# GpSimd sums and gates two attention heads at once, on 128 partitions instead of twice 64

## Chip, cores and metric

One core of a Trainium2 chip. The metric is the device time of one execution in microseconds, median of the runs shown. Engines by the profile's names: PE is TensorE, ACT ScalarE, DVE VectorE, POOL GpSimd, SP the engine that issues most transfers.

## What is computed

Four transformer layers run one after the other on 1024 tokens of width 1024: two of a first kind, two of a second. Each has an attention of eight heads of width 64 whose output is multiplied by a gate, and then an output projection. Cut to what matters here:

```python
# first kind, twice: not causal, eight query heads on two key/value heads
p  = softmax(q @ k.T)                      # per head, 1024 x 1024
ob = p @ v
yb = ob * silu(bg)
y  = concatenate([ya, yb]) @ w_out         # ya: another attention, not touched here

# second kind, twice: causal, with a top-k mask, eight heads on one key/value head
y_b = silu(z_b) * sparse_attention(q, k, val, q_idx, k_idx, w_idx)
y_a = silu(z_a) * u * (w_spatial @ v + b)  # its last two passes run on GpSimd inside the attention
y   = concatenate([y_a, y_b]) @ w_out
```

The gate values `silu(...)` lie in the tile `y` before the attention ends, laid out features by tokens: one chunk of 128 partitions holds two heads of 64 features each. The attention's output is multiplied into them in place.

## The kernel before, in words

`heads_phase` (from line 785) is the attention of eight heads. It is called four times: as `b_` in the two layers of the first kind (`first_layer`, line 1957), and as `x_` in the two of the second kind (`second_layer`, line 2673), where it is causal. The trace's span has the `b_` phases at about 504 to 708 us and 1280 to 1490 us, the `x_` phases at about 1995 to 2151 us and 2656 to 2818 us.

A phase has NB = 64 rows: a row b is one tile of 128 queries of one head against all keys (causal: the keys up to its tile, so 1024 down to 128 columns, longest first). Two heads make a pair, and rows of the two heads of a pair alternate. Every engine runs the same loop over steps g, from -5 to 78, and its instructions are issued in the order of that loop:

- PE `scores` (L1175) at step g-1, for rows g and g+1 together; it waits until DVE has read the scores before (`shifted`).
- DVE `shift` (L1034) takes row g out of PSUM with its maximum; ACT `exponent` (L970) follows in step g; DVE `invert` (L1042) gives the reciprocal of row g-1's sum at step g.
- POOL scales row g-1 by it at step g (L1098, "the scaling", counted by `normed`).
- Four rows of one head are a block n (NSB = 16 blocks, n even is the first head of the pair and n odd the second). PE `turn` (L1136) transposes the scaled rows of block n from step 4n+8 on, and waits for `normed` at max(rows_in(n)) + 1: for an even n this is row 4n+6, scaled at step 4n+7, one step ahead; for an odd n it is row 4n+3, scaled four steps ahead. ACT (L964) and DVE (L1017) split the transposed tile into a high and a low part, and PE multiplies both with the values (L1153, L1154) into PSUM bank 7. A transpose reuses the bank of the third one before it.
- `close(n)` at step 4n+13: ACT copies the upper and lower half of bank 7 into the 64 rows of `o_hi` and `o_lo` that belong to the head (L938, L941; `o_read`), then POOL adds them (L1070, `o_sum`) and multiplies the sum into `y` (L1075, `y_done`). POOL waits for its own sum before it multiplies, and for its product before it goes on.

In the `x_` phases POOL also has sixteen passes of the other mixer, `add_bias` (L1080) and `gate` (L1085) in turn. They stand at the steps at which rows are short: 27 to 32, 43 to 48 and 59 to 62, each behind that step's scaling and behind a `close` that falls on the same step. The closes at steps 29, 45 and 61 are those of the blocks 4, 8 and 12.

The last ACT copies of a phase (block 15) are issued inside `closing_phase` (line 1529), the output projection, behind its first chunk; its fifth chunk (k == 4, the first that the attention has written) waits for all products of POOL (`seam.y_done`, line 1684). ACT splits each chunk and its weights (L1685, L1690), DVE makes the low parts (L1776, L1779), PE multiplies (L1859). SP loads the weights of the later chunks once the last attention product is done (`seam.pv_done`).

What sets the order around the change is this loop of steps, written out by hand, and the counts of the semaphores named here; no planner is involved.

Of the kernel before, what the change touches and what calls it, by code (L numbers as in the profile page):

```python
# [16 lines left out]
ALU = mybir.AluOpType  # L17
# [10 lines left out]
BANK = 512  # L28
# [6 lines left out]
HD = 64  # L35
# [749 lines left out]
def heads_phase(nc, env, tag, groups, queries, group_of, y_of, bias=None, load=(), ahead=(), gating=(), host=None):  # L785
# [8 lines left out]
    QB, RING, SLOTS, NS = 4, 16, 4, 4  # L794
    NP = len(group_of)
    NB, NSB, NG = 2 * T * NP, 4 * NP, len(groups)
    TURN, READ = 8, 13
# [5 lines left out]
    def pair_of(n):  # L803
        return n // 4

    def half_of(n):
        return 1 - n // 2 % 2 if causal else n // 2 % 2
# [46 lines left out]
    with ExitStack() as c:  # L854
# [60 lines left out]
        with Phase(nc, joins=host.ph if host else None, continued=True) as ph:  # L915
# [17 lines left out]
            def close(act, n):  # L933
                rows = slice((n % 2) * HD, (n % 2 + 1) * HD)
                act.wait_ge(pv_done, last_rank[n])
                if n >= 1:
                    act.wait_ge(o_sum, n)
                nc.scalar.activation(o_hi[rows, :], ps[0:HD, 7, :], ACT.Copy).then_inc(o_read, 1)  # L938
                if n >= 1:
                    act.wait_ge(y_done, n)  # L940
                nc.scalar.activation(o_lo[rows, :], ps[HD:2 * HD, 7, :], ACT.Copy).then_inc(o_read, 1)  # L941

            @ph.block.scalar
# [120 lines left out]
            @ph.block.gpsimd  # L1064
            def _(pool):
                def close(n):
                    rows = slice((n % 2) * HD, (n % 2 + 1) * HD)
                    pool.wait_ge(o_read, 2 * n + 2)
                    pool.wait_ge(normed, min(QB * n + READ, NB))
                    nc.gpsimd.tensor_tensor(o_lo[rows, :], o_lo[rows, :], o_hi[rows, :], ALU.add).then_inc(o_sum, 1)  # L1070
                    pool.wait_ge(o_sum, n + 1)
                    y = y_of(2 * pair_of(n) + n % 2, half_of(n))
                    if n == 0 and load:
                        pool.wait_ge(y_in, 16 * len(load))
                    nc.gpsimd.tensor_tensor(y, y, o_lo[rows, :], ALU.mult).then_inc(y_done, 1)  # L1075
                    pool.wait_ge(y_done, n + 1)

                def add_bias(z):
                    total, added, _ = gating[z]
                    nc.gpsimd.tensor_tensor(total, total, added, ALU.add).then_inc(biased, 1)  # L1080

                def gate(z):
                    total, _, y = gating[z]
                    pool.wait_ge(biased, z + 1)
                    nc.gpsimd.tensor_tensor(y, y, total, ALU.mult).then_inc(mixed, 1)  # L1085

                short = [g for g in range(2 * T + 1, NB) if query_tile(g - 1) < 3]
                passes = {short[i]: i for i in range(2 * len(gating))}

                before = steps[2](pool)  # L1090
                for _ in range(alone):
                    next(before)
                for g in range(START, END + 1):
                    next(before, None)
                    if 1 <= g <= NB:
                        b = g - 1
                        pool.wait_ge(recip, b + 1)
                        nc.gpsimd.tensor_scalar(prob(b), prob(b), rr[:, b % NS:b % NS + 1], 0.5, ALU.mult,  # L1098
                                                ALU.mult).then_inc(normed, 1)
                    n = (g - READ) // QB  # L1100
                    if (g - READ) % QB == 0 and 0 <= n < NSB:
                        close(n)
                    if g in passes:
                        (gate if passes[g] % 2 else add_bias)(passes[g] // 2)
# [424 lines left out]
def closing_phase(nc, a, env, source, w_out, x_from, x_to, hh, hl, late, free, post, following, opened, early, mod, seam):  # L1529
# [15 lines left out]
    with ExitStack() as c:  # L1545
# [16 lines left out]
        with Phase(nc, joins=seam.ph) as ph:  # L1562
# [69 lines left out]
            def _(act):  # L1632
# [45 lines left out]
                for k in range(K):  # L1678
                    if k == K - O:
                        act.wait_ge(w_lo, O)  # L1680
                    if k == 1:
                        seam.read_last(act)
                    if k == 4:
                        act.wait_ge(seam.y_done, 4 * seam.pairs)
                    nc.scalar.activation(by_tile(hh[:, k, :]), source(k), ACT.Copy).then_inc(src_hi, 1)  # L1685
                    if k < O:
                        act.wait_ge(opened[k][1], 16)
                    else:
                        act.wait_ge(w_in[(k - O) % R], 16 * ((k - O) // R + 1))
                    nc.scalar.activation(wh[:, k, :], raw_of(k), ACT.Copy).then_inc(w_hi, 1)  # L1690
# [266 lines left out]
def first_layer(nc, a, env, l, hs, hh, hl, early, x_from, x_to):  # L1957
    following = ExitStack()
    with ExitStack() as outer:
# [23 lines left out]
        def w_out(k):  # L1983
# [3 lines left out]
        seam = heads_phase(nc, env, "b_", [(bkv[:, :, i * HD:(i + 1) * HD], bkv[:, :, P + i * HD:P + (i + 1) * HD])  # L1987
                                    for i in range(2)],
                    lambda p: bq[:, :, p * P:(p + 1) * P], [0, 0, 1, 1],
                    lambda h, half: y_b[(h % 2) * HD:(h % 2 + 1) * HD, h // 2, half * BANK:(half + 1) * BANK],  # L1990
                    load=[(y_b[:, n // 2, n % 2 * BANK:(n % 2 + 1) * BANK], env["gates"][1, n]) for n in range(8)],
                    ahead=opening, host=host)
        rs.close()
# [679 lines left out]
def second_layer(nc, a, env, l, hs, hh, hl, early, x_to):  # L2673
    following = ExitStack()
    with ExitStack() as outer:
# [30 lines left out]
        def w_out(k):  # L2706
# [2 lines left out]
        opening = opening_rows(nc, rs, w_out)  # L2709
        seam = heads_phase(nc, env, "x_", [(kv[:, :, 0:HD], kv[:, :, HD:2 * HD])],  # L2710
                    lambda p: q[:, :, p * P:(p + 1) * P], [0] * (B_HEADS // 2),
                    lambda h, half: y[(h % 2) * HD:(h % 2 + 1) * HD, 4 + h // 2, half * BANK:(half + 1) * BANK],
                    bias=lambda qb: masks[:, mask_at(qb):mask_at(qb + 1)], ahead=opening,
                    gating=[(v[:, 4 * h:4 * h + 4, p * P:(p + 1) * P], bs[:, p, :].unsqueeze(1).broadcast_to([P, 4, P]),
                             y[:, p, h * BANK:(h + 1) * BANK].rearrange("p (c t) -> p c t", t=P))
# [59 lines left out]
```

## Time and profile before

| | |
|---|---|
| median of 3 runs | 2925.27 us (2922.64 to 2927.72) |
| profiled execution, its own time | 2926.21 us |
| its span | 2923.8 us (2.4 us of its time lie around the span) |
| PE busy | 2597.6 us, 89% of the span |
| DVE busy | 2016.8 us, 69% |
| ACT busy | 1560.8 us, 53% |
| POOL busy | 1163.6 us, 40%, in 987 instructions |
| POOL in the sums and products (L1070, L1075), all phases | 128 instructions |
| mean granted PE clock | 0.957 |

A share of busy time is an average over stages that have different limits, so the table does not say what POOL's work costs. The rows further down are read stage by stage: in what stretch an engine is waited for, by whom, and for how long. Times in them are microseconds from the start of the span.

### The profile page before, as it was taken

The page shows a single profiled execution, that of the slowest core. Times are in us where ns is not written, and L with a number is a line of the kernel's source. Part 1 is how long each engine was busy: PE and PEld are TensorE (multiplying, and loading weights), DVE is VectorE, ACT ScalarE, POOL GpSimd, SP SyncE. Part 2 cuts the span into 40 slices and gives each one's busy share as a digit, 9 for nine tenths or more (in the row PEclk, how much of TensorE's full clock was granted, in tenths as well). Part 3 has the DMA queues.
Part 4 walks back from the last instruction along what each step waited for, and adds up shares of the span by engine and source line. Part 5 has one row for each costly group of instructions (what it writes and reads, how often), then busy time and mean ns, then how long its engine had stood idle before and what let it go on. Part 6 is the DMA issues. An engine that isn't in the chain of part 4 may idle for free. (4 is left out here: it accounts for less than half of the span.)

```text
span 2923.8 us, 41240 instructions
## 1 busy us (share of the span) xinstructions
PE 2597.6 (89%) x13904; PEld 2064.3 (71%) x13904; DVE 2016.8 (69%) x4296; ACT 1560.8 (53%) x3019; POOL 1163.6 (40%) x987
## 2 busy tenths in 40 slices
PE   6999798999999997989998988996889888996887
PEld 4888666677878885657776776785677675775666
DVE  4473496798445627858965449997767449997766
ACT  4222376788422216748853237665845227674851
POOL 0100387564101006855621005973832004982841
PEclk9999999999999999989999999998999899998999
DMA  4443210101334421001032101110032201110022
GB/s 131 125 155 105 88 35 15 44 1 54 120 97 142 132 60 52 29 8 45 1 135 81 49 21 33 44 48 15 1 137 80 61 23 30 44 40 26 1 94 87
DMA packets 84606, 181.91 MB, mean 62 GB/s; under 512 B 12553, under 2 KB 19721, under 8 KB 84361
## 3 DMA queue, kind: packets, MB, share of 16 engines
q1 hardware_dynamic: 67980, 150.69, 16.1%
q10 hardware_dynamic: 16416, 28.61, 3.3%
q8 instruction: 110, 1.80, 0.3%
q14 instruction: 100, 0.81, 0.1%
HBM read 149.87 MB, written 33.33 MB: 63 GB/s over the span
## 5 line engine op out<-in xcount | busy, mean ns | idle before, releaser
L1418 POOL TENSOR_SCALAR a_prob<-a_prob,a_ratio 128x1024 f32<-128x1024 f32 x64 | 71.9, 1124 | 438.0 <-DVE a_ratio L1376 438.0
L2352 DVE TENSOR_SCALAR_CACHE_REDUCE select_rows<-masks,select_cuts 128x1024 bf16<-128x1024 int16 (+7 forms) x264 | 232.2, 882 | 0.2
L1859 PE MATMUL ps<-o_w_hi,hh 128*128 128x512 f32 x512 | 208.7, 408 | 9.8 <-DVE o_w_lo L1779 9.8
L1859 PE MATMUL ps<-o_w_lo,hh 128*128 128x512 f32 x512 | 204.1, 399 | 0.0
L1859 PE MATMUL ps<-o_w_hi,hl 128*128 128x512 f32 x512 | 204.1, 399 | 0.0
L1835 POOL TENSOR_TENSOR o_rstd<-o_rstd,nhalf 128x1 f32<-128x1 f32 x56 | 46.7, 833 | 376.6 <-DVE o_rstd L1716 220.9
L1098 POOL TENSOR_SCALAR b_prob<-b_prob,a_guest_small 128x1024 f32<-128x1024 f32 x128 | 144.1, 1126 | 129.6 <-DVE a_guest_small L1042 126.9
L1365 DVE CUSTOM_DVE_ANT_0 a_prob<-ps,a_bias 128x1024 f32<-128x1024 f32 x128 | 151.8, 1221 | 52.2 <-PE ps L1491 34.4
L1034 DVE CUSTOM_DVE_ANT_1 b_prob<-ps,a_guest_small 128x1024 f32<-128x1024 f32 x128 | 156.1, 1219 | 33.3 <-PE ps L1175 33.3
L1017 DVE TENSOR_TENSOR a_attn_t_lo<-ps,a_attn_t_hi 128x512 fp32r<-128x512 f32 x256 | 163.7, 680 | 14.2 <-ACT a_attn_t_hi L964 13.7
L2527 PE MATMUL ps<-hh,w_hi 128*128 128x512 f32 x384 | 152.4, 397 | 13.4 <-POOL w_lo L2490 8.4
L970 ACT ACTIVATE b_prob<-b_prob,a_guest_small 128x1024 f32<-128x1024 f32 x128 | 147.5, 1153 | 31.1 <-DVE a_guest_small L1034 30.6
L781 PE MATMUL ps<-hh,w_first 128*128 128x512 f32 x512 | 160.2, 389 | 0.0
L1421 POOL TENSOR_TENSOR a_prob<-a_prob 128x1024 f32<-128x1024 f32 x64 | 157.5, 2461 | 5.3
L1327 ACT ACTIVATE a_prob<-a_prob,a_neg_max 128x1024 f32<-128x1024 f32 x128 | 146.3, 1150 | 23.5 <-DVE a_neg_max L1365 22.9
L964 ACT ACTIVATE a_attn_t_hi<-ps 128x512 fp32r<-128x512 f32 x256 | 139.3, 598 | 35.9 <-PE ps L1136 34.9
L2527 PE MATMUL ps<-hh,w_lo 128*128 128x512 f32 x384 | 150.3, 391 | 0.0
L2527 PE MATMUL ps<-hl,w_hi 128*128 128x512 f32 x384 | 150.2, 391 | 0.0
L589 ACT ACTIVATE w_first<-w_early 128x512 fp32r<-128x512 f32 (+1 forms) x54 | 32.3, 600 | 210.5 <-PE ps L781 200.4
L1136 PE MATMUL ps<-ident,b_prob 128*128 128x128 f32 x1024 | 138.7, 277 | 3.4 <-DVE b_key_stack L1009 1.9
L1136 PEld LDWEIGHTS ps<-ident,b_prob 128*128 128x128 f32 x1024 | 115.3, 141 | 34.3 <-DVE a_attn_t_lo L1017 17.7
L1098 POOL TENSOR_SCALAR x_prob<-x_prob,x_recip 128x896 f32<-128x896 f32 (+7 forms) x128 | 95.3, 748 | 101.6 <-DVE x_recip L1042 99.3
(393 smaller groups left out, 8050.4 us busy)
## 6 DMA issues: line engine op xcount, KB each, us to landing
w_early<-in_w_in SPq DMA_DIRECT2D x108, 256.0 KB, 2.8
ada_w<-in_w_ada ACTq DMA_DIRECT2D x96, 256.0 KB, 2.8
w_raw<-in_w_in SPq DMA_DIRECT2D x78, 256.0 KB, 2.8
ak<-gates SPq DMA_DIRECT2D x32, 256.0 KB, 3.0
xcur<-aq SPq DMA_DIRECT2D x16, 512.0 KB, 4.5
y<-xcur SPq DMA_DIRECT2D x16, 512.0 KB, 3.8
a_bias<-bias_tiles SPq DMA_DIRECT2D x8, 960.0 KB, 4.9
bq<-in_w_out SPq DMA_DIRECT2D x12, 512.0 KB, 3.7
```

The costliest lines, as they stand in the source:

```text
L781: mm = nc.tensor.matmul(o, lhs, rhs, start=(k == 0 and i == 0), stop=(k == K - 1 and i == 2))
L970: nc.scalar.activation(prob(g), prob(g), ACT.Exp, bias=nm[:, g % NS:g % NS + 1], scale=-1.0, accum_out=sums[:, g % NS:g % NS + 1]).then_in ...
L1017: nc.vector.tensor_tensor(atl[:, kk % SLOTS, lo:], ps[:, bank(e), lo:], ath[:, kk % SLOTS, lo:].bitcast(F32), ALU.subtract).then_inc(tl_do ...
L1034: nc.vector.tensor_tensor_reduce(out=row_view(prob(g), g), in0=score_view(g), in1=added, scale=-1.0, scalar=3.0e38, op0=ALU.add, op1=ALU.m ...
L1098: nc.gpsimd.tensor_scalar(prob(b), prob(b), rr[:, b % NS:b % NS + 1], 0.5, ALU.mult, ALU.mult).then_inc(normed, 1)
L1136: mm = nc.tensor.transpose(ps[:, bank(e), i * P:(i + 1) * P], prob(rows_in(n)[i])[:, j * P:(j + 1) * P], ident[:, :])
L1327: nc.scalar.activation(row, row, ACT.Exp, bias=nm[:, g % NS, m:m + 1], scale=-1.0, accum_out=out).then_inc(exped, 1)
L1365: nc.vector.tensor_tensor_reduce(out=row, in0=scores_of(g, m), in1=bias, scale=-1.0, scalar=3.0e38, op0=ALU.add, op1=ALU.min, accum_out=nm ...
L1421: nc.gpsimd.tensor_tensor(row0(g), row0(g), row1(g), ALU.add).then_inc(combined, 1)
L1859: mm = nc.tensor.matmul(o, lhs, rhs, start=(k == 0 and i == 0), stop=(k == K - 1 and i == 2))
L2352: spare_free[z] = mark(nc.vector.tensor_scalar(spare[:, z, 0:(qb + 1) * P], values, against, None, op, ALU.add, accum_out=column(count_of, ...
L2527: mm = nc.tensor.matmul(ps[:, b, :], lhs, rhs, start=(k == 0 and i == 0), stop=(k == K - 1 and i == 2))
```

## The change

POOL closes only the odd blocks, and each close takes both heads of the pair: the sum and the product run on all 128 partitions of `o_lo`, `o_hi` and the chunk of `y`, for one half of the tokens. ACT's copies stay as they are, one pair for each block. Since both heads share one pass, `o_sum` and `y_done` count pairs of blocks: ACT's waits are halved, and so is the one of the closing phase. `y_of` gives the chunk of a pair instead of the half chunk of a head. In the `b_` phases the wait for the loaded gates moves from block 0 to block 1.

```diff
             def close(act, n):
                 rows = slice((n % 2) * HD, (n % 2 + 1) * HD)
                 act.wait_ge(pv_done, last_rank[n])
-                if n >= 1:
-                    act.wait_ge(o_sum, n)
+                if n >= 2:
+                    act.wait_ge(o_sum, n // 2)
                 nc.scalar.activation(o_hi[rows, :], ps[0:HD, 7, :], ACT.Copy).then_inc(o_read, 1)
-                if n >= 1:
-                    act.wait_ge(y_done, n)
+                if n >= 2:
+                    act.wait_ge(y_done, n // 2)
                 nc.scalar.activation(o_lo[rows, :], ps[HD:2 * HD, 7, :], ACT.Copy).then_inc(o_read, 1)
...
                 def close(n):
-                    rows = slice((n % 2) * HD, (n % 2 + 1) * HD)
                     pool.wait_ge(o_read, 2 * n + 2)
                     pool.wait_ge(normed, min(QB * n + READ, NB))
-                    nc.gpsimd.tensor_tensor(o_lo[rows, :], o_lo[rows, :], o_hi[rows, :], ALU.add).then_inc(o_sum, 1)
-                    pool.wait_ge(o_sum, n + 1)
-                    y = y_of(2 * pair_of(n) + n % 2, half_of(n))
-                    if n == 0 and load:
+                    nc.gpsimd.tensor_tensor(o_lo[:, :], o_lo[:, :], o_hi[:, :], ALU.add).then_inc(o_sum, 1)
+                    pool.wait_ge(o_sum, n // 2 + 1)
+                    y = y_of(pair_of(n), half_of(n))
+                    if n == 1 and load:
                         pool.wait_ge(y_in, 16 * len(load))
-                    nc.gpsimd.tensor_tensor(y, y, o_lo[rows, :], ALU.mult).then_inc(y_done, 1)
-                    pool.wait_ge(y_done, n + 1)
+                    nc.gpsimd.tensor_tensor(y, y, o_lo[:, :], ALU.mult).then_inc(y_done, 1)
+                    pool.wait_ge(y_done, n // 2 + 1)
...
-                    if (g - READ) % QB == 0 and 0 <= n < NSB:
+                    if (g - READ) % QB == 0 and 0 <= n < NSB and n % 2:
                         close(n)
...
                     if k == 4:
-                        act.wait_ge(seam.y_done, 4 * seam.pairs)
+                        act.wait_ge(seam.y_done, 2 * seam.pairs)
...
-                    lambda h, half: y_b[(h % 2) * HD:(h % 2 + 1) * HD, h // 2, half * BANK:(half + 1) * BANK],
+                    lambda p, half: y_b[:, p, half * BANK:(half + 1) * BANK],
...
-                    lambda h, half: y[(h % 2) * HD:(h % 2 + 1) * HD, 4 + h // 2, half * BANK:(half + 1) * BANK],
+                    lambda p, half: y[:, 4 + p, half * BANK:(half + 1) * BANK],
```

## Rows read from the trace of the kernel before

**Rows 1.** Waits of PE over the whole span: us in total, times, longest us

```profile
PE ps L1136 <- POOL x_prob L1098: 4.2, 4, 1.8
```

**Rows 2.** Group of instructions on POOL, by shape: count, busy us, mean ns, idle before

```profile
L1080 POOL TENSOR_TENSOR v<-v,s_b 128x512 f32<-128x512 f32 x16 | 20.6, 1290 | 0.5
```

**Rows 3.** Windows: length, busy of PE, PEld, DVE, ACT, POOL, PE clock, DMA share, GB/s

```profile
1320.00:1464.00 144.00, 139.62 (x934) 106.99 (x933) 128.78 (x258) 128.58 (x235) 88.13 (x75) 1.00 0.04 16
```

**Rows 4.** Timeline of POOL, second x_ phase, steps 61 to 64

```profile
2794.61 0.48 POOL L1098 TENSOR_SCALAR x_prob<-x_prob,x_recip 128x256 f32<-128x256 f32 x1
2795.78 1.29 POOL L1070 TENSOR_TENSOR x_o_lo<-x_o_lo,x_o_hi 64x512 f32<-64x512 f32 x1 [0.69 <-ACT x_o_lo L941]
2797.15 1.27 POOL L1075 TENSOR_TENSOR y<-y,x_o_lo 64x512 f32<-64x512 f32 x1
2798.50 1.29 POOL L1080 TENSOR_TENSOR v<-v,s_b 128x512 f32<-128x512 f32 x1
2799.76 0.48 POOL L1098 TENSOR_SCALAR x_prob<-x_prob,x_recip 128x256 f32<-128x256 f32 x1
2800.20 1.27 POOL L1085 TENSOR_TENSOR y<-y,v 128x512 f32<-128x512 f32 x1
2801.44 0.72 POOL L1098 TENSOR_SCALAR x_prob<-x_prob,x_recip 128x128 f32<-128x128 f32 x2
```

**Rows 5.** Timeline of DVE and PE beside it, same steps

```profile
2796.22 0.16 DVE L1042 RECIPROCAL x_recip<-x_sums 128x1 f32<-128x1 f32 x1 [0.57 <-ACT x_prob L970]
...
2798.26 0.16 DVE L1042 RECIPROCAL x_recip<-x_sums 128x1 f32<-128x1 f32 x1
...
2799.88 0.34 PE L1154 MATMUL ps<-x_attn_t_lo,x_values 128*128 128x384 f32 x1
...
2801.97 0.63 PE L1136 MATMUL ps<-ident,x_prob 128*128 128x128 f32 x4 [1.75 <-POOL x_prob L1098]
```

**Rows 6.** Timeline of PE, the same steps of the first x_ phase

```profile
2133.66 0.33 PE L1154 MATMUL ps<-x_attn_t_lo,x_values 128*128 128x384 f32 x1
...
2135.75 0.63 PE L1136 MATMUL ps<-ident,x_prob 128*128 128x128 f32 x4 [1.76 <-POOL x_prob L1098]
```

**Rows 7.** Timeline of PE, end of pair 0 (steps 15 to 17)

```profile
2696.46 1.67 PE L1175 MATMUL ps<-x_key_stack,x_query_stack 64*128 64x512 f32 x12
...
2699.25 0.60 PE L1136 MATMUL ps<-ident,x_prob 128*128 128x128 f32 x4
...
2701.20 1.49 PE L1175 MATMUL ps<-x_key_stack,x_query_stack 64*128 64x448 f32 x12 [0.66 <-DVE x_neg_max L1034]
```

**Rows 8.** Timeline of PE, end of pair 1 (steps 31 to 33)

```profile
2730.99 1.67 PE L1175 MATMUL ps<-x_key_stack,x_query_stack 64*128 64x512 f32 x12
...
2734.00 0.63 PE L1136 MATMUL ps<-ident,x_prob 128*128 128x128 f32 x4
...
2735.73 1.49 PE L1175 MATMUL ps<-x_key_stack,x_query_stack 64*128 64x448 f32 x12 [0.66 <-DVE x_neg_max L1034]
```

**Rows 9.** Timeline of POOL, DVE and ACT where the second x_ phase meets its projection

```profile
2818.08 2.15 POOL L1075 TENSOR_TENSOR y<-y,x_o_lo 64x512 f32<-64x512 f32 x1
...
2819.01 2.30 DVE L1779 TENSOR_TENSOR o_w_lo<-o_raw,o_w_hi 128x1024 fp32r<-128x1024 f32 x1
...
2822.31 1.05 ACT L1685 ACTIVATE hh<-y 128x1024 fp32r<-128x1024 f32 x1
2822.36 1.21 DVE L1779 TENSOR_TENSOR o_w_lo<-closing_rows,o_w_hi 128x1024 fp32r<-128x1024 f32 x1
```

**Rows 10.** Windows, columns of rows 3: second x_ tail, its projection's start, the first's

```profile
2804.00:2814.00 10.00, 8.35 (x28) 6.28 (x28) 3.24 (x7) 4.96 (x11) 5.08 (x4) 0.50 0.00 1
2818.00:2822.00 4.00, 4.00 (x13) 3.15 (x12) 4.00 (x3) 4.00 (x5) 2.15 (x1) 0.63 1.03 405
...
2149.00:2155.00 6.00, 5.38 (x13) 4.25 (x14) 5.11 (x4) 5.97 (x8) 3.43 (x2) 0.50 1.01 397
```

**Rows 11.** Chain that ended last: start us, us, what

```profile
2816.95 88.94 PE ps L1859 x384
```

## The prediction

> **What bounds the kernel now.** I read the waits of PE first, since PE is the busiest engine: POOL's arithmetic can only cost time where somebody waits for it. Over the whole span PE waits for POOL's scaling in an attention phase four times, 4.2 us together, the longest 1.8 us, all of them in the `x_` phases [rows 1]. That is the first measure of what can be won. DVE and ACT show no wait for POOL in these phases: the scaled rows are needed back only four steps later.
>
> Then stage by stage. In the `b_` phases PE is busy for 139.62 of 144 us at full clock, with POOL busy for 88.13 [rows 3]: PE is the bound there, and the reader should see that POOL has 56 us to spare. The `x_` phases are different, because POOL has the sixteen passes of the other mixer, and these stand at the steps where rows are short and steps last least. The timeline of POOL at steps 61 to 64 shows a chain without a gap: scaling of row 60, sum, product, `add_bias`, scaling of row 61, `gate`, then rows 62 and 63 [rows 4]. PE finished what it had with a product that began at 2799.88, and then sat until 2801.97 for row 62, which `turn` of block 14 needs [rows 5]. The first `x_` phase has the same wait, 1.76 us [rows 6]. These two are 3.5 of the 4.2 us.
>
> **The change, part by part.**
>
> *Removed: the POOL passes of the even blocks.* 8 blocks in each of 4 phases, 2 instructions each: 64 of 128 instructions go. One pass lasts 1.27 to 1.29 us; from the start of a sum to the start of what follows its product it is 2798.50 - 2795.78 = 2.72 us [rows 4]. So POOL is freed of 32 x 2.72 = 87 us, nearly all of it beside other work. What of this lies on a path is counted next.
>
> *The `b_` phases: 0.* A close holds back one or two scalings, then POOL waits for DVE again; with POOL busy 61% of the time and PE 97% [rows 3], what hides the passes is PE's own work. If that cover were gone, at most the 32 closes' worth would count, but nothing in rows 1 asks for it.
>
> *The `x_` phases, step 61 (block 12).* The removed close is exactly the one in front of this stall. I rebuild POOL's chain without it. Row 60's scaling ends at 2795.09. `add_bias` follows and takes 1.26 us to the next start: 2796.35; row 61's reciprocal is ready at 2796.38, so scaling 61 starts about 2796.5 (readers of a reciprocal start some 0.1 to 0.2 behind it) and the `gate` at 2797.0, to 2798.2 [rows 4, 5]. Row 62's reciprocal ends at 2798.42 [rows 5], so its scaling runs about 2798.6 to 2799.0. PE has work until then: it starts its last product at 2799.88, and a transpose behind such a product follows 0.17 us later where nothing holds it (that spacing is also what lies between the end of pair 0's last product and the transpose at 2699.25, which stands at +2.79 in its pattern [rows 7]). So PE goes on at 2800.05 instead of 2801.97: **1.92 us**, with POOL ahead by almost 1 us. The first phase gives 2135.75 - 2133.66 - 0.17 = **1.92 us** as well [rows 6]. What comes behind (the last transposes, copies and products of blocks 14 and 15) waits only for itself, and the output projection and its transfers start from the last product, so I take it that all of it moves forward. Bounds: the recorded waits alone, 1.75 and 1.76, less about 0.4 where the low parts of the split are late next, so 1.3 a phase from below; and the whole removed 2.72 us from above, if more than PE's own stall was in it.
>
> *The `x_` phases, steps 29 and 45 (blocks 4 and 8): 0.* Here too a close and the passes make one chain, and the transpose of the next block comes late: it starts 3.01 us after the scores in pair 1 (2734.00 - 2730.99), 2.79 us in pair 0, where there are no passes (2699.25 - 2696.46). But the next scores start after 4.74 us in both (2735.73 - 2730.99 and 2701.20 - 2696.46) [rows 7, 8]. They wait for DVE to empty the scores before them, and that hides the 0.22 us. At the end of the last pair there are no more scores, which is why the same delay shows only there. Bounds: nothing, and 0.22 x 4 = 0.9 us.
>
> *The other even closes of the `x_` phases (steps 13, 21, 37, 53, 69): 0.* The one at step 53 has the rest of rows 1, (4.2 - 3.5) / 2 = 0.35 us a phase. Its cover is ACT, which is in the middle of an exponential when the transposes come. Bounds: 0 and 0.7 us in all.
>
> *Made wider: the passes of the odd blocks.* 64 instructions go from 64 to 128 partitions. POOL's pass of the same kind on 128x512 lasts 1290 ns in the mean [rows 2], against 1.29 and 1.27 us on 64x512 [rows 4]: 64 x 0.02 = 1.3 us at most on POOL, none of it waited for. Hence 0.
>
> *Moved: the even head's gating, one block later (four steps), and the waits.* ACT's copies now wait for the pair before, which POOL has closed three or four steps earlier; before, it was the block before, four steps earlier. No new instruction and no transfer is issued, SP's and ACT's queues keep their order, and POOL's queue loses waits. The gates' load is waited for four steps later, nothing. At the seam the last product (block 15) keeps its place. It ends at 2820.23 and its reader, ACT's fifth chunk, starts at 2822.31 [rows 9]: 2.1 us of cover, and both move together.
>
> A rule is to be weighed here. In rows 9 the last product takes 2.15 us instead of 1.27, and DVE's subtraction of two SBUF tensors 2.30 instead of 1.21: they meet in each of the four seams. If they shared a path in proportion to rows, a product on 128 partitions would cost DVE its 1.1 us a second time, 4.4 us in four seams. Read to the end, the rows speak for taking turns: the product ends at 2820.23, and DVE is done 1.1 us after that, one undisturbed subtraction. The Trainium skill, "SBUF — State Buffer", section "Who interferes with whom", says it as a rule: the port pair that both engines use is locked for a whole instruction and not shared. By that rule the seams cost nothing more; by proportional sharing the sum would be 4.4 us worse.
>
> **The sum.** 2 x 1.92 = 3.84 us less. Against the profiled execution's own time (2926.21, span 2923.8 and 2.4 around it) this is 2922.4. That execution stands 0.94 us above the median, so from the median 2925.27 I get **2921.4**, or -0.13%. A measurement of this kernel can tell about 0.2%, 5.9 us, from no change: the forecast lies within it.
>
> **The rivals.**
> - *PE's clock stays up in the tail (17%).* In the second phase PE ran at 0.50 from 2804 to 2814 [rows 10], its level of 1.2 GHz, soon behind the idle stretch that the change takes away. Without the stall that tail may keep 2.4 GHz. Its 8.35 us of PE work would halve, which gives 0 us back if none of it is on the path and 4.2 if all is; I take half, 2.1, so 2919.3. Against it: the tails have other idle stretches, and PE was slow behind them too.
> - *Another wait takes the stall's place (13%).* The bank of a transpose is freed by DVE's subtraction, and blocks 14 and 15 are a chain of single small instructions. If that chain, not POOL, sets the end, some 1 us is left of 3.84: 2924.3. For it: everything behind 2802 waits on something. Against: DVE and ACT have nothing to do during the stall.
> - *The low clock moves onto the projection (9%); this one ends slower.* PE's fall came in the tail, where latency rules; the start of the first projection had 6 us at 0.50 with 13 products, 0.46 us each, against 88.94 / 384 = 0.23 us each over the second [rows 10, 11]. That is 3.0 us lost; the second, at 0.63 over 4 us, spent 3 us at the low level and lost about 1.5. If the shift in time puts 10 us, as long as the low stretch of the tail, on each projection, each loses 5.0: 10.0 - 4.5 - 3.84 = +1.7, 2926.9. It decides once the projections lose 1.9 us more apiece.
> - *The wide product blocks DVE for longer (3%)*: 4.4 - 3.8 = +0.6, 2925.9; spoken against above.
> - *Each close on the chain was real time (3%).* Three per `x_` phase stand before passes: 6 x 2.72 = 16.3 us, 2909. Against it, the equal 4.74 us of rows 7 and 8.
> - That the change does not do what it says I rule out: the count of passes follows from the loop.
>
> **How the numbers follow.** The forecast has 55%. Its own range, from 1.3 to 2.72 us a phase, is 2919.8 to 2922.7, and the median moves by a good 1 us between sets of runs. The range 2917.0 to 2926.5 takes in the clock rival, the next wait and the port; the chain rival and most of the other clock rival are left out. Faster by over 0.2% means below 2919.4: a good half of the clock-up rival, the chain rival, and a little noise of the forecast, 0.15. Slower by over 0.2%, above 2931.1, needs the low clock at its worst: 0.03. The rest, 0.82, is within.
>
> **What would show it.** POOL has 923 instructions, and 64 sums and products on 128x512 at about 1.28 us. PE's wait for POOL at step 64 is gone in both `x_` phases and the transpose follows 0.17 us behind the product. From scores to scores at the pairs' ends it is still 4.74 us. The `b_` phases keep their length. The last product and DVE's subtraction still take about 2.15 and 2.3 us. The prediction is wrong if the `b_` phases shorten, if the tail behind 2802 takes as much longer as the stall gave, or if the projections lose more at the low clock.

## The result and the profile after

The changed kernel took 2914.08 us (median of 5 runs, 2911.96 to 2917.51) against 2923.36 us for the kernel before beside it: a ratio of 0.9969, 95% interval 0.9959 to 0.9980. A second comparison (label e9_after_again) gave 2910.48 against 2921.36, 0.9968 (0.9956 to 0.9981). So the change takes off about 9 to 11 us, with an interval that reaches from 5.6 to 12.9 us. The forecast was 3.8 us less, 2921.4, and its range ended at 2917.0. The sign was right and the size was not. Part of the distance to 2921.4 is the base: the forecast was taken from a median of 2925.27 us over three runs, and over the five runs beside the changed kernel the kernel before stands at 2923.36, 1.9 us lower.

The first lines of the page after; in the table of before POOL had 1163.6 us in 987 instructions, PE 2597.6 us:

```profile
span 2913.3 us, 41118 instructions
...
PE 2593.8 (89%) x13904; PEld 2063.4 (71%) x13904; DVE 2016.9 (69%) x4296; ACT 1560.9 (54%) x3019; POOL 1083.9 (37%) x923
```

POOL's 64 sums and products, by line and shape (minimum, median, maximum ns of one, first and last start):

```profile
L1069 POOL TENSOR_TENSOR b_o_lo<-b_o_lo,b_o_hi x16: 1277/1286/1299, 561.1 to 1488.3; 128x512 f32<-128x512 f32 x16
L1069 POOL TENSOR_TENSOR x_o_lo<-x_o_lo,x_o_hi x16: 1280/1292/1297, 2033.4 to 2805.9; 128x512 f32<-128x512 f32 x16
...
L1074 POOL TENSOR_TENSOR ak<-ak,b_o_lo x16: 1272/1292/2152, 562.4 to 1489.6; 128x512 f32<-128x512 f32 x16
L1074 POOL TENSOR_TENSOR y<-y,x_o_lo x16: 1276/1280/2149, 2034.8 to 2807.2; 128x512 f32<-128x512 f32 x16
```

The reader is to see that an instruction on 128 partitions lasts 1.28 to 1.29 us at the median, as one on 64 did in [rows 4], and that half of them are gone; the maxima of 2152 and 2149 ns are the last product of a phase, which meets DVE.

The timeline of POOL in the second `x_` phase, answering to [rows 4] (lines stand one higher than before):

```profile
2786.05 0.59 POOL L1097 TENSOR_SCALAR x_prob<-x_prob,x_recip 128x384 f32<-128x384 f32 x1
2786.60 1.29 POOL L1084 TENSOR_TENSOR y<-y,v 128x512 f32<-128x512 f32 x1
2787.86 0.49 POOL L1097 TENSOR_SCALAR x_prob<-x_prob,x_recip 128x256 f32<-128x256 f32 x1
2788.31 1.29 POOL L1079 TENSOR_TENSOR v<-v,s_b 128x512 f32<-128x512 f32 x1
2789.72 0.48 POOL L1097 TENSOR_SCALAR x_prob<-x_prob,x_recip 128x256 f32<-128x256 f32 x1
2790.17 1.28 POOL L1084 TENSOR_TENSOR y<-y,v 128x512 f32<-128x512 f32 x1
2791.75 0.37 POOL L1097 TENSOR_SCALAR x_prob<-x_prob,x_recip 128x128 f32<-128x128 f32 x1 [0.30 <-DVE x_recip L1042]
```

Between the scaling of row 60 (2787.86) and `add_bias` (2788.31) there is no sum and no product any more, and the scaling of row 62 now waits 0.30 us for DVE instead of standing in a queue. The timeline of PE at step 64, second phase and then first, answering to [rows 5, 6]:

```profile
2793.11 0.34 PE L1153 MATMUL ps<-x_attn_t_lo,x_values 128*128 128x384 f32 x1
2793.29 0.60 PE L1135 MATMUL ps<-ident,x_prob 128*128 128x128 f32 x4
...
2130.66 0.34 PE L1153 MATMUL ps<-x_attn_t_lo,x_values 128*128 128x384 f32 x1
2130.84 0.60 PE L1135 MATMUL ps<-ident,x_prob 128*128 128x128 f32 x4
```

0.18 us from product to transpose in both, where it was 2.09: 1.91 us less in each, as forecast. PE's wait for POOL's scaling, the one row of [rows 1], is in no line of the waits any more.

What was not forecast stands behind it. The *tail* is the stretch from the transposes of block 14 to the projection's first matmul. Windows over it, with length, PE's busy time, its granted clock, DMA share and GB/s: second phase of after, then the same stretch of before, then 10 us of the tail of after.

```profile
2793.29:2806.11 12.82, 7.07 (x42) 1.00 0.13 40
```

```profile
2801.97:2816.95 14.98, 10.12 (x40) 0.66 0.11 24
```

```profile
2794.00:2804.00 10.00, 6.36 (x36) 1.00 0.00 1
```

The tail lasts 12.82 us instead of 14.98, at 1.00 (2.4 GHz) instead of a mean of 0.66, with 0.50 (1.2 GHz) in its main part [rows 10]. PE's timeline shows where those 2.16 us were. The first products of the tail's two blocks in after, then in before:

```profile
2795.89 0.47 PE L1152 MATMUL ps<-x_attn_t_hi,x_values 128*128 128x512 f32 x1 [1.25 <-ACT x_o_lo L941]
2796.20 0.39 PE L1153 MATMUL ps<-x_attn_t_lo,x_values 128*128 128x512 f32 x1
...
2800.56 0.47 PE L1152 MATMUL ps<-x_attn_t_hi,x_values 128*128 128x512 f32 x1 [1.34 <-ACT x_o_lo L941]
```

```profile
2804.61 0.77 PE L1153 MATMUL ps<-x_attn_t_hi,x_values 128*128 128x512 f32 x1 [1.25 <-ACT x_o_lo L941]
2805.17 0.63 PE L1154 MATMUL ps<-x_attn_t_lo,x_values 128*128 128x512 f32 x1
...
2810.68 0.77 PE L1153 MATMUL ps<-x_attn_t_hi,x_values 128*128 128x512 f32 x1 [0.89 <-ACT x_o_lo L941]
```

PE stands idle twice in the tail in both kernels, for 0.9 to 1.3 us, so it looks like a stretch where its speed costs nothing. But ACT's copy, for which it waits there, waits for PE's last product before it. The two blocks are one chain with PE in it: 4.67 us from block to block at full clock (2800.56 - 2795.89), 6.07 us at half (2810.68 - 2804.61). That is 1.40 of the 2.16 us; 0.72 more lies between the second block and the projection's first matmul (2806.11 - 2800.56 against 2816.95 - 2810.68).

From the last product ahead of the stall to the 384th TensorE matmul counted from the projection's first, whatever its line, before took 109.50 us in the first `x_` phase and 105.61 in the second; after took 105.53 and 101.56. That is 3.97 and 4.05, **8.0 us** together, of the 10.9 by which the two profiled executions differ (2926.21 and 2915.29). Half is the stall, half the clock behind it. (In the second phase the count ends with the projection's last matmul. In the first, 76 matmuls of other lines run among its 384, so that the projection ends 16.4 us later; up to that end the difference is 3.97 us too.)

The other steps of the prediction can be read off as well. The end of pair 1 in after, answering to [rows 8]:

```profile
2724.23 1.67 PE L1174 MATMUL ps<-x_key_stack,x_query_stack 64*128 64x512 f32 x12
...
2727.02 0.49 PE L1135 MATMUL ps<-ident,x_prob 128*128 128x128 f32 x3
...
2728.96 1.28 PE L1174 MATMUL ps<-x_key_stack,x_query_stack 64*128 64x448 f32 x10 [0.66 <-DVE x_neg_max L1034]
```

The transposes come 2.79 us behind the scores (3.01 before), the next scores after 4.73 (4.74 before): POOL's late scaling was hidden there. At the ends of pairs 0 and 2 it is the same: 4.7 us from scores to scores in both kernels. The seam, POOL and then DVE, answering to [rows 9]:

```profile
2807.24 2.15 POOL L1074 TENSOR_TENSOR y<-y,x_o_lo 128x512 f32<-128x512 f32 x1
```

```profile
2808.17 2.31 DVE L1778 TENSOR_TENSOR o_w_lo<-o_raw,o_w_hi 128x1024 fp32r<-128x1024 f32 x1
```

2.15 and 2.31 us against 2.15 and 2.30: a product on twice the partitions holds DVE up no longer. And in the second `b_` phase the 999 matmuls from 1325.2 us on (1325.1 in after) took 155.87 us before, 155.89 after.

### The profile page after: what moved, and what is told of

The parts are those of the page before. It is cut to its first block and busy times, and to the rows that moved or that the text cites. A ratio compares the mean times of both kernels' runs of the same rounds, so it can differ in the third digit from the quotient of the medians.

```text
span 2913.3 us, 41118 instructions
## 1 busy us (share of the span) xinstructions
PE 2593.8 (89%) x13904; PEld 2063.4 (71%) x13904; DVE 2016.9 (69%) x4296; ACT 1560.9 (54%) x3019; POOL 1083.9 (37%) x923
```

## The experiments

Every time of the kernel before below is the median of its runs beside those of the experiment. Under *x_ 1* and *x_ 2* stands, for each profiled execution and each `x_` phase: the stall (last real product to block 14's transpose), the tail (from there to the projection's first matmul), and the whole from that product to the 384th matmul counted from the projection's first, in us.

| label | us | before | ratio (95%) | x_ 1: stall, tail, whole | x_ 2: stall, tail, whole |
|---|---|---|---|---|---|
| (before) | | | | 2.09, 13.87, 109.50 | 2.09, 14.98, 105.61 |
| (after) | 2914.08 | 2923.36 | 0.9969 (0.9959, 0.9980) | 0.18, 12.83, 105.53 | 0.18, 12.82, 101.56 |
| e1_b_only | 2919.45 | 2921.89 | 0.9995 (0.9986, 1.0004) | 2.10, 14.98, 109.39 | 2.09, 14.99, 105.64 |
| e2_x_only | 2914.73 | 2921.89 | 0.9978 (0.9969, 0.9987) | 0.17, 12.82, 105.38 | 0.18, 12.82, 101.55 |
| e3_only_12 | 2917.87 | 2921.89 | 0.9985 (0.9976, 0.9994) | 0.18, 12.82, 107.06 | 0.17, 12.82, 101.55 |
| e4_all_but_12 | 2919.89 | 2921.89 | 0.9997 (0.9988, 1.0006) | 2.10, 14.98, 109.43 | 2.10, 14.98, 105.61 |
| e5_fill_stall | 2918.96 | 2921.15 | 0.9991 (0.9983, 1.0000) | 2.13, 12.84, 109.24 | 2.11, 12.85, 104.76 |
| e6_hold_61 | 2917.88 | 2921.15 | 0.9989 (0.9980, 0.9998) | 1.62, 14.98, 109.26 | 1.61, 14.97, 105.62 |
| e7_passes_late | 2915.04 | 2921.15 | 0.9977 (0.9967, 0.9988) | 0.18, 12.81, 105.37 | 0.18, 12.82, 101.55 |
| e8_fill_seam | 2906.33 | 2921.15 | 0.9947 (0.9934, 0.9959) | 0.18, 12.82, 102.80 | 0.18, 12.81, 101.29 |
| e9_after_again | 2910.48 | 2921.36 | 0.9968 (0.9956, 0.9981) | 0.18, 12.82, 106.12 | 0.18, 12.82, 101.55 |
| e10_fill_seam_again | 2908.64 | 2921.36 | 0.9961 (0.9948, 0.9975) | 0.18, 12.82, 105.49 | 0.18, 12.82, 101.26 |
| e11_before_filled | 2919.03 | 2921.36 | 0.9990 (0.9981, 0.9999) | 2.11, 12.85, 108.93 | 2.11, 12.85, 103.26 |
| e12_before_again | 2921.86 | 2921.22 | 1.0003 (0.9994, 1.0012) | 2.09, 12.85, 107.33 | 2.09, 14.98, 105.58 |

**One part at a time (e1 to e4).** The kernel before with a condition that says of which odd blocks n the close takes the even one along; the waits count accordingly. Each run has one of the four `return` lines:

```diff
+    def merged(n):
+        return not causal                    # e1_b_only
+        return causal                        # e2_x_only
+        return causal and n == 13            # e3_only_12: blocks 12 and 13 of x_ alone
+        return not (causal and n == 13)      # e4_all_but_12: everything else
+    def own_close(n):
+        return n % 2 == 1 or not merged(n + 1)
...
-                    if (g - READ) % QB == 0 and 0 <= n < NSB:
+                    if (g - READ) % QB == 0 and 0 <= n < NSB and own_close(n):
```

> Both heads at once in the two b_ phases only; the x_ phases as before. My theory (PE's own work covers POOL there): 0, so within 1.5 us of before, and the two x_ tails as before, with the 1.75 us wait of PE for POOL and the low clock behind it. Rival (the b_ phases gain too, and are part of the 9 us): 2 to 3 us less.

> Both heads at once in the two x_ phases only. My theory now: the stall (1.93 us a phase) and the low clock of the tail (1.1 and 2.2 us) are all of the gain that is the change's, so 6 to 8 us less than before, as much as the whole change but for 1 us. Rival (b_ phases share it): only 4 to 5 us less.

> Only blocks 12 and 13 of the x_ phases are closed together, so only the close at step 61 goes: 4 of 128 POOL instructions fewer. My theory: this one close carries all of it, 6 to 8 us less, with 12.8 us from the transpose of block 14 to the first matmul of the projection. Rival (every close in front of passes costs its time, steps 29 and 45 too): about a third, 2 to 3 us less.

> The whole change, but blocks 12 and 13 of the x_ phases are closed one by one as before. My theory: 0, within 1.5 us of before: 60 of the 64 passes gone and nothing won. Scores to scores at the ends of pairs 0 to 2 stay 4.74 us. Rival: 2 us or more less, from steps 29 and 45 and the b_ phases.

In the trace the four divide cleanly. Where blocks 12 and 13 share a close (e2, e3) the stall is 0.17 to 0.18 us and the tail 12.82, where they do not (e1, e4) it is 2.09 to 2.10 and 14.98, and all the other closes together, 60 removed instructions in e4, change neither. By the run times e2 has most of the gain, e1 and e4 have intervals that hold 1, and e3 stands in between: 4.0 us less, 0.9985, where 8.0 would be 0.9973, just outside its interval. Its first projection took 94.06 us against 92.39 in e2, for a stretch of low clock inside the projection that e2's profiled execution did not have; whether its other executions had it too can't be seen. The medians of e1 and e4, 2.44 and 2.00 us less than before, miss their theories (within 1.5 us) and stand where their rivals had them, so here it is the traces that decide. In e1 the same 999 matmuls of the second `b_` phase took 155.82 us against 155.87, so that the `b_` phases gained nothing from the merged closes; and e4 has the stall and the tail of before. What else can lower such a median is taken up under "What stays open".

**The stall filled (e5).** The kernel before, and TensorE is given work where it stood idle:

```diff
+                    if causal and e == ("attn", 14, 0):
+                        pe.wait_ge(shifted, NB)
+                        for _ in range(16):
+                            nc.tensor.transpose(ps[:, 0, 0:P], ident[:, :], ident[:, :])
```

> The kernel before, with 16 transposes of the identity, whose result nobody reads, put on TensorE right ahead of the transposes of block 14 in both x_ phases, so that TensorE works where it stood idle for 1.75 us. GpSimd's passes and the wait stay as they are. Theory (the idle itself lets the clock fall in the tail): the transposes of block 14 start as late as before, about 2.1 us after the last matmul of the product ahead of them, but the tail from there to the projection's first matmul falls from 14.98 (13.87) us to 12.82 in both phases; from the last product to the projection's 384th matmul some 2.1 us less in each, 4.2 in all: 0.9986 of the kernel before. Rival (the clock falls there for another reason, as the lateness of block 14 against the rest, and the change happened to shift it): the tail stays at 14.98, and the time is unchanged, or up to 0.3 us longer in each phase.

PE's timeline at step 64 of the second phase, and windows over the tail and over the projection's first 6 us:

```profile
2800.04 0.34 PE L1158 MATMUL ps<-x_attn_t_lo,x_values 128*128 128x384 f32 x1
2800.21 1.91 PE L1113 MATMUL ps<-ident 128*128 128x128 f32 x16
2802.15 0.41 PE L1140 MATMUL ps<-ident,x_prob 128*128 128x128 f32 x2
```

```profile
2804.00:2814.00 10.00, 5.71 (x29) 1.00 0.09 13
```

```profile
2815.00:2821.00 6.00, 6.00 (x14) 0.50 1.02 413
```

The transposes of block 14 are as late as ever, 2.11 us behind the product, but the clock is at 1.00 where before it was at 0.50, and the tail lasts 12.85 us; the first phase has 12.84. So the low clock in the tail goes with TensorE's idleness, and neither with the lateness of the block nor with POOL. The rival, by which the tail stays at 14.98, falls. The timed ratio alone would not say so: its interval, 0.9983 to 1.0000, holds both the theory's 0.9986 and no change. The full 4.2 us were not won: in the second phase the projection began at 0.50 for 6 us and took 89.80 instead of 88.54, so that 0.85 us was left; in the first, 0.26 us, with a projection of 94.27. A low stretch that is driven out of one place can turn up in the next.

**The stall put back (e6).** The kernel after, with two passes of 64x512 on POOL at step 61 of the `x_` phases (the output times ones):

```diff
+                def hold(n):
+                    pool.wait_ge(o_read, 2 * n + 2)
+                    for i in range(2):
+                        nc.gpsimd.tensor_tensor(o_lo[0:HD, :], o_lo[0:HD, :], env["ones"][0:HD, 0:1].broadcast_to([HD, BANK]), ALU.mult).then_inc(held, 1)
+                        pool.wait_ge(held, i + 1)
...
+                    if causal and g == 61:
+                        hold(12)
```

> The kernel after the change, with two 64x512 passes of GpSimd (the lower half of the output times ones, which changes nothing) put back in the x_ phases at step 61 alone, where the closing of blocks 12 and 13 has been taken from four passes to two. Theory (all of the gain comes from the turns of GpSimd at this one step, the stall and the clock behind it): the stall of about 2.1 us ahead of the transposes of block 14 is back in both phases, the tail is back at 14.98 us, and the whole gain of 8.0 us goes: as long as the kernel before, 1.000 of it (0.9995 to 1.0005). Rival (what counts is the load of GpSimd over the whole phase, or b_): at least half of the gain stays, 0.9985 or less.

POOL and PE in the second phase, and a window over the tail:

```profile
2786.25 2.14 POOL L1090 TENSOR_TENSOR x_o_lo<-x_o_lo,ones 64x512 f32<-64x512 f32 x2 [0.70 <-ACT x_o_lo L942]
2788.47 1.30 POOL L1080 TENSOR_TENSOR v<-v,s_b 128x512 f32<-128x512 f32 x1
```

```profile
2790.34 0.33 PE L1162 MATMUL ps<-x_attn_t_lo,x_values 128*128 128x384 f32 x1
2791.96 0.63 PE L1144 MATMUL ps<-ident,x_prob 128*128 128x128 f32 x4 [1.28 <-POOL x_prob L1104]
```

```profile
2794.00:2804.00 10.00, 8.36 (x28) 0.52 0.00 1
```

The two passes together came out 2.14 us long instead of 2.6, so the stall is 1.61 to 1.62 us; the tail is back at 14.97 to 14.98 in both phases. The whole, 109.26 and 105.62, is that of before although the stall is 0.5 us shorter, because the low clock reaches further into the projection: in the second phase its first 16 matmuls take 5.84 us instead of 5.35. One stall at one step brings the clock down with it. The timed ratio, 0.9989, lies between the two expectations (its interval holds the theory's 0.9995 and the rival's 0.9985), so that the traces carry this verdict and the time does not.

**The passes moved instead (e7).** The kernel before; blocks 12 and 13 close as ever, but the last two passes of the other mixer stand five steps later, at 66 and 67 instead of 61 and 62. The expectation calls them the closing of blocks 12 and 13; what the edit moves is the last `add_bias` and the last `gate`:

```diff
+                if gating:
+                    passes = {g if i < 14 else g + 5: i for g, i in passes.items()}
```

> The kernel before, with the closing of blocks 12 and 13 of each x_ phase (two gating passes) moved from steps 61 and 62 to steps 66 and 67, behind the scaling that block 14 waits for; all passes stay 64 partitions high and as many as before. Theory (it is a matter of order in GpSimd's queue): the stall ahead of block 14 is gone without any wide pass, the clock stays up in the tail, 12.82 us, and the gain is that of the change, about 8.0 us: 0.9973 of the kernel before. What could take from it: the moved passes fall where GpSimd has blocks 15's work, and the closing of the last blocks comes later, behind the last product; if the projection waits for it, 1.3 to 5 us of the gain go in each phase. Rival (fewer passes are what counts): under half of the gain, 0.9987 or more.

0.9977, stall 0.18 and tail 12.81 to 12.82 in both phases, the whole at 105.37 and 101.55: the effect of the change on the tail to 0.2 us, with not one instruction fewer on POOL (987). The feared wait of the projection did not come. What the change wins at this place is a place in POOL's queue; the 64 instructions saved are the means.

**The seams filled (e8, e10).** If idle time of PE is paid twice, the idle time ahead of each projection (1.9 us in the `b_` phases of after, 2.7 in the `x_` phases) should be paid twice as well. The kernel after, with

```diff
+                pe.wait_ge(shifted, NB)
+                for _ in range(24):
+                    nc.tensor.transpose(ps[:, 0, 0:P], ident[:, :], ident[:, :])
         return Seam(ph, pv_done, len(rank), o_read, y_done, NP, mixed, len(gating), scored, NB // 2, turned, len(order),
```

> The kernel after the change, with 24 transposes of the identity, whose result nobody reads, at the end of each of the four eight-head phases on TensorE, where it stands idle for 2.3 to 2.9 us ahead of the projection. Theory (idle of TensorE, not only its length, is paid a second time by the clock): the stretch of granted clock 0.5 to 0.6 in the first 3 to 4 us of each projection goes, some 8 matmuls take 0.23 in place of 0.43 us, 1.6 us less in each of four places: up to 6.4 us less than the kernel after, 0.9950 of the kernel before. Rival (the clock falls there whatever TensorE does, or the transposes keep VectorE's or ScalarE's seam waiting): no gain, or up to 1 us lost in each: 0.997 to 0.998.

> The kernel after with 24 unread transposes at each of the four seams, once more: its first timing was 7.7 us under the kernel after, while its trace shows at the seams themselves only 0.25 to 0.6 us less in each of four projections over their first 48 matmuls (the 1.6 us won by the higher clock is mostly waited for again in the next 24), and the rest in single stretches of low clock elsewhere. Theory A (the fill is worth what the seams show): 1.0 to 2.5 us below the changed kernel run beside it, and the first comparison was helped by chance: 0.9965 to 0.9970 of the kernel before. Theory B (it is a gain of the program): 6 to 8 us below it, 0.9947 of the kernel before, and the stretches of low clock that lack now are the same as in its first execution.

The first comparison gave 2906.33 us; the second gave 2908.64, 1.84 us below the changed kernel run beside it (2910.48), which is in the 1.0 to 2.5 us of theory A of the second expectation, though the intervals of the ratios overlap widely. Its ratio, 0.9961, is a little below A's 0.9965 to 0.9970, and its interval, from 0.9948, barely leaves out theory B's 0.9947. The trace says why it is no more. A window over the first 4 us of the projection in e8, its timeline, and then PE's waits for the low parts of the weights in e8 and in after (us, times, longest):

```profile
2137.00:2141.00 4.00, 3.98 (x18) 1.00 1.04 416
```

```profile
2140.99 0.39 PE L1861 MATMUL ps<-o_w_hi,hl 128*128 128x512 f32 x1
2141.55 0.47 PE L1861 MATMUL ps<-o_w_hi,hh 128*128 128x512 f32 x1 [0.17 <-DVE o_w_lo L1781]
...
2143.82 0.47 PE L1861 MATMUL ps<-o_w_hi,hh 128*128 128x512 f32 x1 [0.65 <-DVE o_w_lo L1781]
```

```profile
PE ps L1861 <- DVE o_w_lo L1781: 2.7, 6, 0.7
```

```profile
PE ps L1858 <- DVE o_w_lo L1778: 9.1, 4, 2.7
```

The clock is up, and the first 16 matmuls take 3.74 to 3.76 us in each of the four projections where after has 5.2 to 5.4. But then PE waits for DVE's low parts of the next chunk (in after the four waits are the idle times ahead of the projections; in e8 these are filled, and six short waits stand inside the projections): over 48 matmuls only about 0.3 us is left in an `x_` phase (12.61 and 12.63 against 12.33 and 12.37). The slow start had run beside DVE's work. This version has the lowest times of all that were run, by a margin over the changed kernel that the runs do not settle.

**Both fills on the kernel before (e11), and the kernel before against itself (e12).** e11 has the edits of e5 and e8 together; e12 has none.

> The kernel before with both fills: 16 unread transposes in the stall ahead of block 14 in both x_ phases, and 24 at each of the four seams. GpSimd does all that it did before. Theory (half of the change's gain is the stall itself, half the clock behind it): the stall stays (2.1 us from the last product to block 14's transposes), the clock stays up behind it (tail 12.82 us) and at the projection's start (first 16 matmuls 3.75 us), so it is 2 x 1.93 = 3.9 us above the changed kernel with filled seams: 0.9960 of the kernel before if that one comes at 0.9947 again, 0.9980 if it comes at 0.9967. Rival (idle of TensorE has nothing to do with it): no more than 1 us below the kernel before, 0.9997 to 1.001.

> The kernel before once more, timed against itself, with a second profiled execution. All kernels of this study that keep the stall came 2.0 to 3.3 us below the kernel before. Theory (that is the scatter of this comparison: single stretches of low clock come and go between executions of one kernel, 1.5 to 5 us at a time): the ratio comes between 0.9990 and 1.0010 and its interval holds 1; in the trace the stall is 2.09 us and the tail 14.98 us (13.87 where the low clock falls later), as before, while at least one stretch elsewhere, such as the one from 1245 to 1325 us, which lasted 4.7 us less in six other executions, differs by over 1.4 us from the first. Rival (the kernels with the stall were truly faster than before by 2 to 3 us): 0.9998 to 1.0002, and the stretch from 1245 to 1325 us lasts as long as in the first profiled execution.

e11's traces are as its theory said at the places it named: stall 2.11, tail 12.85, 3.75 us for the first 16 matmuls. Its second phase is 2.0 us above e10's (103.26 against 101.26), the stall alone. But its time, 0.9990, misses the expected 0.9960 to 0.9980; its profiled execution had low stretches of 1.6 us in the middle of both a `b_` and an `x_` projection that e10's did not have.

e12 corrects the theory. PE's timeline in its first phase, and windows over its two tails:

```profile
2134.66 0.52 PE L1136 MATMUL ps<-ident,x_prob 128*128 128x128 f32 x3 [1.76 <-POOL x_prob L1098]
```

```profile
2136.00:2146.00 10.00, 5.74 (x30) 1.00 0.01 3
2800.50:2810.50 10.00, 8.09 (x27) 0.50 0.00 0
```

The stall is there both times, 2.09 us, but behind the first the clock stayed up. The low clock behind the stall is thus not a fixed price: this first phase takes 107.33 us where the other execution of the same kernel took 109.50. Over five profiled executions with the stall (before, e1, e4, e6, e12) 9 of 10 tails had it, one of these only in part; over nine without idle time there (after, e2, e3, e5, e7 to e11) none of 18 was lengthened. In four of the 18 (one each in e3 and e9, both in e5) a low stretch begins 0.4 to 3.6 us before the projection's first matmul, and the tail still lasts 12.82 to 12.85 us.

## Why the prediction was wrong, by its own steps

- *The stall, 1.92 us a phase:* right. 1.91 measured in both, and the rebuilt chain of POOL held: DVE's reciprocal came last for row 62, not POOL.
- *The `b_` phases, 0:* the trace shows 0.02 us over 156 us, and e1's interval holds 1.
- *Steps 29 and 45 and the other even closes, 0:* right in the trace, 4.7 us between scores at the ends of pairs 0 to 2, as before; in e4 they leave both `x_` ends unchanged.
- *The wider passes, 0:* right, medians of 1.28 to 1.29 us.
- *The seams:* right. The port was weighed by reading the two instructions to their end, and they came out at 2.14 to 2.15 and 2.30 to 2.31 us in the four seams, with twice the partitions.
- *"What comes behind waits only for itself, and all of it moves forward":* this is the step that failed. It moved forward and also became shorter, by 2.16 us in the second phase and by 2.06 in the first (1.04 in the tail, 1.02 in the projection behind it, nearly all of it at its start), because PE ran at full clock where it had run at half. The prediction had the effect as a rival, with 17%, and mis-sized it twice. It took 2.1 us for one phase, because [rows 10] showed the low clock in one tail; the first tail was not looked at, and has half of it. And it counted the rival as a matter of chance between two stories, when the idle stretch in front of the low one was being removed. The term belonged in the sum with 2.1 us for each phase, which is halfway between nothing and what the words "8.35 us of PE work would halve" allow. With it the forecast would have been 2917.2, and 2915.3 from the base of 2923.36.
- *Against it the prediction held that the tails have other idle stretches.* They do, 1.25 and 1.34 us in after, and the clock stays up between them. With 1.28 us at step 64 as well (e6), it fell. So the length of one idle stretch does not decide it alone. Nor does the same stall always have the same effect, as e12 shows. What else it takes is not shown.
- *The rival that the low clock moves onto the projection (9%)* was true in small: in e5 it did, for 1.3 us. In the changed kernel it did not in the first profiled execution; in the second (e9) the first `x_` projection's first 16 matmuls took 6.16 us instead of 5.33.
- *The range* was too narrow below. It had 4.4 us under the forecast, where the clock term alone is 4.2 and two sets of runs of the changed kernel differ by 3.6 us; and the base moved by 1.9.

The Trainium skill, "TensorE: Matmul & The Clock Gate", Part 1, says that the slower clock is the default and that TensorE's recent activity releases it, and that the moment varies from run to run. The rows agree with the first: with TensorE kept at work through the stall, the granted clock in the tail is 1.00 (e5) where it was 0.50 (before). As for the second, the moment varies here too: behind the same 2.09 us stall the first tail has a low stretch of 3.4 us in one execution of the kernel before and none in the other (e12).

**What stays open.** The traces show 8.0 us at two known places; the runs 9.3 and 10.9 us, with intervals that hold 8.0. The 8.0 are of one pair of executions: over the four pairings of before and e12 with after and e9 the same two stretches give 5.2 to 8.0 us, 4.0 to 4.1 of it always in the second phase and 1.2 to 4.0 in the first. Kernels that keep the stall came out 2.0 to 3.3 us under before (e1, e4, e5, e6, e11), where before against itself is at 1.0003; only for e5 and e11, with their fills, was some such gain expected. Laid matmul by matmul over the trace of before, that of after is a further 1.0 us shorter at 460 to 500 us, ahead of the first `b_` phase, and 1.9 us at 1610 to 1640 us, both in parts that the change does not touch; elsewhere there are smaller differences both ways. Between the two traces of before neither place differs; in e4 the second does, by the same 1.9 us. One stretch stands out, at about 1245 to 1325 us, ahead of the first pass of the second `b_` phase that an edit touches, at 1325.3 us (first matmul to last, us; behind it the time of it that PE spent at 0.50):

```
79.9  20  before, e12, e4, e5, after
75.2  10  e1, e2, e3, e6, e7, e11
76.8  14  e8, e10
74.4  10  e9
```

It goes with the granted clock. It varies between two executions of the same kernel (after and e9), but not between the two of before, so it is open whether it is chance or hangs on something in the program. No experiment was aimed at it, and which part of the 9.3 and 10.9 us it accounts for is not known.

## What to carry to other kernels

Where TensorE waits, look at the granted clock behind the wait as well as at the wait, in every place where the pattern occurs (here the low clock came 1.8 to 2.5 us behind the wait's end). If it is at half there and the engine is one link of a chain, the wait can cost more than its length: here 1.91 us of stall cost 2.06 and 2.16 us again. A few transposes that nobody reads, put into the wait, tell the two parts apart in the trace. And when work is removed from a queue, name the one instruction that stood behind it: moving that work five steps (e7) had the same effect on the tail as the change.

## What the runs showed that was not expected

- An idle stretch of 1.3 to 1.8 us of TensorE at step 64 was followed by 1.2 GHz in the tail in 9 of 10 cases: for some 10 us in six, 12.6 in the two of e6, 3.4 in one. It made the tail 2.15 to 2.17 us longer, 1.04 in the last case. In none of the four tails behind a stretch filled with transposes (e5, e11) did this happen.
- An engine that itself waits 0.9 to 1.3 us twice in a stretch can be what sets the stretch's length: 4.67 us from block to block at full clock, 6.07 at half.
- Full clock at an `x_` projection's start won 1.6 us over 16 matmuls, and 1.3 of it was gone again after the next 32, in which PE waited for DVE.
- A pass of 64x512 with a broadcast operand lasted 1.03 us (e6, all four of them), where the sum of two tiles takes 1.29.
